# The opening of a hybrid gMLP and neighbourhood-attention layer: squares, normalisations and first modulations placed anew, identity products on TensorE

### What does this kernel compute?

```python
def rms_norm(x, g):
    y = x * lax.rsqrt(jnp.mean(x * x, axis=-1, keepdims=True) + EPS)
    return y * g

shift, scale, gate = jnp.split(jax.nn.silu(c) @ w_ada + b_ada, 3, axis=-1)
h = rms_norm(x, norm_g) * (1.0 + scale) + shift     # x: 4096 x 1024
z = h @ w_in                                        # w_in: 1024 x 3584
a_u, a_v, a_g, b_q, b_k, b_v, b_g = jnp.split(z, SPLIT_POINTS, axis=-1)
...
out_a = chunk_sgu(a_u, a_v, a_g, ...)               # gMLP gate over chunks of 128
out_b = neighborhood_attention(q, k, v, ck, cv, rpb) * jax.nn.silu(b_g)
x = x + gate * (jnp.concatenate([out_a, out_b], axis=-1) @ w_out)
```

### What does the change do?

The four squares all go to ScalarE, in order, and the four normalisations to VectorE. TensorE multiplies the identity with itself 24 times before the first transposes, 4 times after each of the first three tiles and 8 times after the first modulation; these results are not used. The first modulation is summed ahead of the last tile's transposes; the second and third move between the products of step 0. The load of the second modulation piece comes behind the first two weights, and the first weight is rounded and split earlier. Removed semaphores and two waits that only count otherwise are left out below.

```diff
--- before.py
+++ after.py
@@ -66,6 +66,7 @@
 
 
 B_MOD, QUADS = 4, 4
+WARM_UP, WARM_ON = 24, 4
 B_X = ((7, 1), (0, 5), (2, 3), (6, 1))
 B_RSTD = 4
 B_TURN = (1, 2, 3)
@@ -274,7 +273,7 @@
 
     def x_norm_count(t):
 
-        return (x1_normed, 1) if t == 1 else (x_normed, max(t, 1))
+        return x_normed, t + 1
 
     def taken(t, half):
@@ -282,10 +281,6 @@
         if t < 2:
             return x_taken_act, 2 * t + half + 1
         return (x_taken_dve, t - 1) if half else (x_taken_act, t + 3)
-
-    def x_square_count(t):
-
-        return t + 1 - (t >= 1) - (t >= 3)
 
     def normed_place(t):
         return (normed_first, normed_second, x_third, x_fourth)[t]
@@ -345,7 +340,7 @@
         def _(sp):
             def load_x(t):
                 if t >= FIRST + 2:
-                    sp.wait_ge(x_squared, x_square_count(t - 2))
+                    sp.wait_ge(x_squared, t - 1)
                 elif t >= FIRST:
                     sp.wait_ge(*x_norm_count(t - FIRST))
                 sp.dma_start(x_place(t)[:], x_d[t]).then_inc(x_arrived(t)[0], 16)
@@ -380,12 +375,11 @@
             for t in range(FIRST):
                 load_x(t)
             load_mod(0)
-            load_mod(1)
             for j in range(KT):
                 load_w(2 * j)
                 load_w(2 * j + 1)
-                if j + 2 < KT:
-                    load_mod(j + 2)
+                if j + 1 < KT:
+                    load_mod(j + 1)
 
             load_x(FIRST)
             load_columns(FIRST)
@@ -624,10 +618,10 @@
                 turn_heads(t, turn_bank(t))
 
 
-            pe.wait_ge(ident_ready, 1)
-            for t in range(FIRST):
-                for half in range(2):
-                    turn_x(t, half)
+            def warm(count, bank=B_X[FIRST - 1][0]):
+
+                for _ in range(count):
+                    nc.tensor.matmul(banks[:, bank, 0:P], ident[:], ident[:], start=True, stop=True)
 
             def sum_mods(j):
@@ -652,9 +646,17 @@
                                             start=True, stop=True)
                 last.then_inc(mods_turned, 1)
 
-            for j in range(2):
-                sum_mods(j)
-                turn_mods(j)
+            pe.wait_ge(ident_ready, 1)
+            warm(WARM_UP)
+            for t in range(FIRST - 1):
+                for half in range(2):
+                    turn_x(t, half)
+                warm(WARM_ON)
+            sum_mods(0)
+            for half in range(2):
+                turn_x(FIRST - 1, half)
+            turn_mods(0)
+            warm(2 * WARM_ON, B_X[0][0])
             for j in range(KT):
                 pe.wait_ge(w_split, 2 * j + 2)
                 pe.wait_ge(h_split, j + 1)
@@ -663,8 +665,17 @@
                         last = tile_product(t, bank, weights, j)
                         if j == KT - 1:
                             last.then_inc(done, 1)
-                    if j + 2 < KT:
-                        (sum_mods if weights is w_a else turn_mods)(j + 2)
+                        if j == 0 and weights is w_a:
+                            if t == 1:
+                                sum_mods(1)
+                            if t == 2:
+                                turn_mods(1)
+                        if j == 0 and weights is w_b and t == 1:
+                            sum_mods(2)
+                    if 0 < j < KT - 2 and weights is w_a:
+                        sum_mods(j + 2)
+                    if j < KT - 2 and weights is w_b:
+                        turn_mods(j + 2)
                     if j == KT - 1 and weights is w_a:
                         spread_rstd(FIRST)
@@ -912,15 +923,10 @@
 
             def square_x(t):
                 act.wait_ge(*x_arrived(t))
-                if t >= 2:
-                    act.wait_ge(x_squared, x_square_count(t) - 1)
+                if t:
+                    act.wait_ge(x_squared, t)
                 nc.scalar.activation(junk[:], x_place(t)[:], ACT.Square, accum_out=x_sumsq[:, t:t + 1]
                                      ).then_inc(x_squared, 1)
-
-            def norm_x(t):
-                act.wait_ge(x_rooted, t + 1)
-                nc.scalar.activation(normed_place(t)[:], x_place(t)[:], ACT.Copy, scale=x_rstd[:, t:t + 1]
-                                     ).then_inc(x_normed, 1)
 
             def take_mods(j):
                 act.wait_ge(mods_summed, j + 1)
@@ -999,23 +1005,23 @@
 
 
             tanh_cond()
-            square_x(0)
-            norm_x(0)
-            square_x(2)
-            norm_x(2)
-            take_x(0, 0)
-            norm_x(3)
-            take_x(0, 1)
-            take_x(1, 0)
-            take_x(1, 1)
+            for t in range(FIRST):
+                square_x(t)
+            for t in range(2):
+                for half in range(2):
+                    take_x(t, half)
+            take_mods(0)
             take_x(2, 0)
+            round_w(0)
             take_x(3, 0)
-            take_mods(0)
             make_first_h(0)
+            round_w(1)
             take_mods(1)
-            round_w(0)
-            round_w(1)
-            for j in range(1, KT):
+            for n in (2, 3):
+                round_w(n)
+            make_first_h(1)
+            take_mods(2)
+            for j in range(2, KT):
                 make_first_h(j)
                 round_w(2 * j)
                 round_w(2 * j + 1)
@@ -1175,10 +1181,7 @@
                                         ).then_inc(w_split, 1)
 
             def mean_x(t):
-                if t in (1, 3):
-                    dve.wait_ge(x_squared_dve, 1 + t // 2)
-                else:
-                    dve.wait_ge(x_squared, x_square_count(t))
+                dve.wait_ge(x_squared, t + 1)
                 nc.vector.tensor_scalar(x_meansq[:, t:t + 1], x_sumsq[:, t:t + 1], 1.0 / D, EPS,
                                         ALU.mult, ALU.add).then_inc(x_meaned, 1)
@@ -1262,13 +1265,10 @@
                 nc.vector.tensor_scalar(a_col[:, :, j], scale, scale1[:, j:j + 1],
                                         cols[:, C_NORM + j:C_NORM + j + 1], ALU.add, ALU.mult).then_inc(cols_made, 1)
 
-            def square_x(t):
-                dve.wait_ge(*x_arrived(t))
-                if t > 1:
-                    dve.wait_ge(x_squared_dve, 1)
-                nc.vector.tensor_tensor_reduce(
-                    out=square_out[:], in0=x_place(t)[:], in1=x_place(t)[:], scale=1.0, scalar=0.0, op0=ALU.mult,
-                    op1=ALU.add, accum_out=x_sumsq[:, t:t + 1]).then_inc(x_squared_dve, 1)
+            def norm_x(t):
+                dve.wait_ge(x_rooted, t + 1)
+                nc.vector.tensor_scalar(normed_place(t)[:], x_place(t)[:], x_rstd[:, t:t + 1], None, ALU.mult
+                                        ).then_inc(x_normed, 1)
 
 
             dve.wait_ge(cond_tanhed, 1)
@@ -1288,29 +1288,33 @@
                                     ).then_inc(consts_ready, 1)
 
             mean_x(0)
-            square_x(1)
             mean_x(1)
-            dve.wait_ge(x_rooted, 2)
-            nc.vector.tensor_scalar(normed_place(1)[:], x_place(1)[:], x_rstd[:, 1:2], None, ALU.mult
-                                    ).then_inc(x1_normed, 1)
-            mean_x(2)
-            square_x(3)
-            mean_x(3)
+            for t in range(FIRST):
+                norm_x(t)
+                if t + 2 < FIRST:
+                    mean_x(t + 2)
             take_x(2)
-            take_x(3)
             dve.wait_ge(consts_ready, 1)
             make_cols(0)
+            take_x(3)
+            split_w(0)
             for j in range(KT):
                 dve.wait_ge(h_rounded, j + 1)
                 own = slice(0, FIRST * P)
                 nc.vector.tensor_tensor(act_lo[:, j, own], hf[j % 2][:, own], act_hi[:, j, own].bitcast(F32),
                                         ALU.subtract).then_inc(h_split, 1)
                 if j == 0:
+                    split_w(1)
                     make_cols(1)
-                split_w(2 * j)
-                split_w(2 * j + 1)
-                if 0 < j < KT - 1:
-                    make_cols(j + 1)
+                    split_w(2)
+                    split_w(3)
+                if j == 1:
+                    make_cols(2)
+                if j > 1:
+                    split_w(2 * j)
+                    split_w(2 * j + 1)
+                    if j + 1 < KT:
+                        make_cols(j + 1)
             mean_x(FIRST)
             mean_x(FIRST + 1)
             sum_heads(0)
```

More of the change, by code:

```diff
@@ L160, in build_program @@
     gate_bc = sb("gate_bc", [P, D])
-    square_out = gate_bc
     (*w_mod, xn_T), (k_T,) = overlay(
@@ L228, in build_program @@
     x_squared, x_meaned, x_rooted, x_normed = sem("x_squared"), sem("x_meaned"), sem("x_rooted"), sem("x_normed")
-    x_squared_dve, x1_normed = sem("x_squared_dve"), sem("x1_normed")
     columns_in, rstd_spread = sem("x_columns_in"), sem("x_rstd_spread")
@@ L409, in _ @@
```

(2 more changed lines are left out.)

### What did one profiled run look like?

How to read it: one execution, slowest core, us unless ns; L and a number is a source line. 1 busy time by engine, 2 the same in 40 slices (tenths; PEclk the granted TensorE clock), 3 DMA queues, 4 the chain that set the end, 5 groups by cost and what they waited for, 6 DMA issues and landing times.

```text
span 403.1 us, 5972 instructions; the slowest of 8 cores (399.4 to 403.1 us)
## 1 busy us (share of the span) xinstructions
PE 372.1 (92%) x2166; PEld 305.9 (76%) x2166; DVE 226.4 (56%) x491; ACT 192.0 (48%) x386; POOL 89.8 (22%) x84
## 2 busy tenths in 40 slices
PE   0879999999999999996999999997799989999996
PEld 0647677888888888885788888886688878888784
DVE  2342424787768543889515774255586677421654
ACT  3643536585546344456425723255586566511400
POOL 4200000340222110151350620017344356000000
PEclk9969999999999999999899999999899999999999
DMA  7998754477776809814799236133457753320322
GB/s 215 319 336 241 233 157 121 147 147 183 179 169 121 197 6 251 262 58 157 177 230 328 78 113 186 28 100 115 146 160 207 226 163 116 107 107 0 106 104 104
DMA packets 41729, 64.49 MB, mean 160 GB/s; under 512 B 17668, under 2 KB 22276, under 8 KB 40676
## 3 DMA queue, kind: packets, MB, share of 16 engines
q1 hardware_dynamic: 41700, 64.12, 56.2%
HBM read 57.29 MB, written 7.01 MB: 160 GB/s over the span
## 4 chain that ended last, share of the span: by engine, by line
PE 67%; issue 14%; POOL 7%; DVE 5%; ACT 5%; DMA 2%; SPq 0%; POOLq 0%; DVEq 0%; ACTq 0%
PE banks L311 19%; PE banks L313 19%; PE banks L312 19%; POOL bias L568 5%; PE banks L825 2%; PE banks L803 2%; DVE w_a L1174 2%; PE banks L641 2%; DVE q L1252 1%; DMA x_t<-x_rows 1%; DMA w_raw<-weights 1%; PE banks L614 1%; ACT q L997 1%; PE banks L765 1%; POOL branch L577 1%
## 5 line engine op out<-in xcount | busy, mean ns | idle before, releaser
L311 PE MATMUL banks<-w_a,act_hi 128*128 128x512 f32 x160 | 64.7, 404 | 2.1 <-DVE w_b L1174 1.7
L313 PE MATMUL banks<-w_a,act_lo 128*128 128x512 f32 x160 | 63.4, 396 | 0.0
L312 PE MATMUL banks<-w_a,act_hi 128*128 128x512 f32 x160 | 63.3, 395 | 0.0
L911 ACT ACTIVATE w_a<-w_raw 128x512 fp32r<-128x512 f32 x64 | 38.4, 625 | 50.0 <-DMA w_raw<-weights 41.8
L1174 DVE TENSOR_TENSOR w_a<-w_raw,w_a 128x512 fp32r<-128x512 f32 x56 | 38.7, 716 | 26.8 <-ACT w_a L911 26.7
L568 POOL TENSOR_TENSOR bias<-mask,bias 128x440 f32<-128x440 f32 x32 | 36.9, 1164 | 33.4 <-DMA bias<-bias_tables 33.4
L311 PE MATMUL banks<-act_hi,w_a 128*128 128x512 f32 x96 | 38.8, 404 | 2.3 <-DVE w_a L1174 2.3
L1113 ACT ACTIVATE scores<-scores,least 128x696 f32<-128x696 f32 x32 | 28.0, 876 | 24.9 <-DVE least L1457 24.7
L313 PE MATMUL banks<-act_hi,w_a 128*128 128x512 f32 x96 | 38.1, 397 | 0.0
L312 PE MATMUL banks<-act_lo,w_a 128*128 128x512 f32 x96 | 38.0, 396 | 0.0
L311 PEld LDWEIGHTS banks<-w_a,act_hi 128*128 128x128 f32 x160 | 30.6, 191 | 8.9 <-DVE w_b L1174 1.8
(11 more groups left out here) (136 smaller groups left out, 715.5 us busy)
## 6 DMA issues: line engine op xcount, KB each, us to landing
w_raw<-weights SPq DMA_DIRECT2D x72, 256.0 KB, 4.1
w_mod<-w_mod SPq DMA_DIRECT2D x8, 1024.0 KB, 9.0
bias<-bias_tables SPq DMA_DIRECT2D x32, 220.0 KB, 3.6
x_t<-x_rows SPq DMA_DIRECT2D x8, 512.0 KB, 5.7
w_gate<-w_gate SPq DMA_DIRECT2D x8, 512.0 KB, 5.1
x_cols<-x_columns SPq DMA_DIRECT2D x6, 512.0 KB, 6.9
v_win<-v_rows SPq DMA_DIRECT2D x12, 240.0 KB, 4.3
v_rows<-v_sb SPq DMA_DIRECT2D x32, 80.0 KB
```

The costliest lines, as they stand in the source:

```text
L311: nc.tensor.matmul(bank, left[0], right[0], start=first, stop=False)
L312: nc.tensor.matmul(bank, left[0], right[1], start=False, stop=False)
L313: return nc.tensor.matmul(bank, left[1], right[0], start=False, stop=last)
L911: nc.scalar.activation(w_slot(n)[:, 0, :], raw[n % RAW][:], ACT.Copy).then_inc(w_hi, 1)
```

### What were the times without the change?

| what | before |
|---|---|
| median of 3 runs | 406.44 us (405.67 to 423.16) |
| the profiled execution's own time | 404.88 us |
| span of the slowest core in it | 403.1 us (cores: 399.4 to 403.1) |
| TensorE matmul busy | 372.1 us, 92% of the span |
| VectorE, ScalarE, GpSimd busy | 226.4, 192.0, 89.8 us |
| chain that ended last | TensorE 67%, issue 14%, GpSimd 7%, VectorE 5%, ScalarE 5%, DMA 2% |
| granted TensorE clock by slices of 10.1 us | 0.9 or more in all but the third, which has 0.6 |

### What was predicted before the run?

The prediction took a serial chain to bound the opening and never-idle TensorE the rest. Earlier first product 2.5 plus clock 2.5 minus moved modulations 1.3 gave 3.7 us saved: 402.5 us, range 399.5 to 405.5.

### Faster or slower?

About level: a run takes 0.47% less time than it did.

The changed kernel takes 403.83 us (median of 20 runs, 401.86 to 408.05), the kernel before 406.09 us in the same series. The ratio is 0.9953 with a 95% interval of 0.9935 to 0.9971: a gain of half a per cent, 2.3 us by the medians, clear of the noise and well inside 2%. Some executions of either kernel run in a slower state, with the cores of one die at a lower granted clock; the ratios and mean spans here leave them out, the medians do not.

A forecast was written before the change was run, and what follows sets the result against it.

The forecast's parts named there:

- First product at 21.5 us, 2.5 us earlier: Opening: reordered squares, normalisations and modulations were to start TensorE's first product at 21.5 us instead of 23.96, 2.5 us earlier.
- identity products between the tiles as the delay: Opening: identity products between the transposes were to delay them by about 2 us, counted against the earlier first product.
- 0.8 as the forecast read it from core 0: Opening: the last tile's normalisation, at 14.72 us on core 0, was to start near 13.9 us, when that tile is in.
- The clock, 2.5 us: Opening: identity products were to fill TensorE's mostly idle stretch and keep full clock, saving about 2.5 us.
- twelve slow products: Opening of the kernel before: first twelve matmuls took 0.43 us each, later ones 0.23, about 2.5 us lost.
- chance of seven in ten: Opening: full clock expected about seven times in ten; with a cold start only about 1.2 us saved in all.
- The moved modulations, 1.3 us back: First step: doing the two modulations moved behind the first products was to cost some 1.3 us.
- What the beginning saves should be kept to the end: Behind the first product: eight steps of 6.5 us follow without idling, so the opening's saving should last to the end.
- TensorE never idle behind the first product: Rest of the kernel: TensorE was taken to be never idle once the first product starts, at 23.96 us before the change.
- The two terms that were too large: Opening: the earlier first product, 2.5 us, and the clock held at full speed, 2.5 us.

### Why the prediction had the right time, by the wrong parts

The forecast was 402.5 us, a gain of 3.7, and the kernel took 403.83 us, a gain of 2.3. The time lay in the range. The parts of the sum did not come out.

**The main cause of the gain is the identity products on TensorE.** Put into the kernel before by themselves, with its old order, they gave a ratio of 0.9964 (0.9944 to 0.9984) and took 2.1 us off the mean span of a core (from its first to its last instruction, over all cores and runs). In the profile of that kernel 0.4 us of the gain lie in the opening and 0.7 us behind the last transposes of the attention; the rest is not located. The whole change took off 2.2 us. The new order by itself gave 0.9987 (0.9967 to 1.0007), no gain that can be told from none in the time of the slowest core, though it took 1.3 us off the mean span; so the two do not add up, and what they share is not shown. The identity products work by more than the clock in the opening, which was all that the forecast gave them.

**"First product at 21.5 us, 2.5 us earlier": mis-sized.** It was 1.5 us earlier (22.7 and 22.5 us as means over eight cores, in two profiles). The forecast had named identity products between the tiles as the delay, about 2 us. Without those twelve the first product came at 22.66 us, no earlier: they cost some 0.3 us where the clock holds, and without them it fell among the first tiles on four of eight cores (with them on seven of 40). The delay is another: the first modulation, 1.0 us long, stands ahead of the last tile's transposes, and where no identity products fill the time it waits for its weights, on five of eight cores. The last tile, whose normalisation starts 0.4 us earlier (14.16 instead of 14.58 us, as means over the eight cores) and not 0.8 as the forecast read it from core 0, waits behind it. No run puts the first modulation back behind that tile.

**"The clock, 2.5 us": mis-sized.** Products at half clock in the opening fell from 9 to 2 per core, of 0.20 us excess each: 1.4 us. The forecast had read twelve slow products from core 0, which had the most; the mean was 9. Its chance of seven in ten that the clock would hold was too high: in two profiles of after it never fell in the opening on seven of sixteen cores; on the other nine it fell at or just behind the last pause of 2.2 us, on two of these among the first tiles as well. That this pause does it was shown by filling it with nine more identity products: no product of the opening ran at half clock on any core, and the eight steps end 0.8 us earlier. The slowest core hardly gained by that: on it the clock fell earlier, behind a pause of 2.5 us that follows the first 24 identity products. On pairs of cores of after that start together such a fall makes the first product 1.6 us later.

**"The moved modulations, 1.3 us back": right in kind, too small.** From the first product to the end of step 0, the first of the eight, a core at full clock took 7.81 us instead of 6.15, 1.66 us more for the one modulation that is new in that step. So 1.5 us of earlier start are spent in step 0. That is why the order alone ended the eight steps only 0.4 us earlier.

The opening thus gave 1.0 us where 3.7 were forecast (the first transposes of keys, behind the eight steps, start at 79.4 instead of 80.4 us).

**"What the beginning saves should be kept to the end": kept, but it was not all.** The step that failed is this silence on the rest of the kernel: the sum gives it nothing, and without a reason. Behind the last transposes of the attention 45.7 and 46.1 us became 45.1, a gain of 0.8 us with unchanged code. In the kernel before, a transfer of instructions (some 16 KB, from 0.28 MB in 17 transfers) falls on the load of the last four weights on every core, and TensorE waits for those weights on four of eight cores in the first profile and on seven in the second, 0.2 to 1.1 us. The identity products make TensorE's program longer and so move that transfer. As many short products at the very start, which left the opening as it was, moved it too, brought the stretch to 45.3 us and took 0.9 us off the mean span. Twenty short ones more in the changed kernel, 256 records of loads and matmuls in all, put the transfer back on all cores and the stretch back to 45.7 us. This part of the gain is an accident of length.

**Near 190 us the cause stays open.** The forecast had TensorE never idle behind the first product. But it stands still for 1.6 to 2.7 us there, waiting for split weights, in both kernels, and behind this pause the clock falls on some cores: on 13 of 16 in two profiles of before, on 3 of 16 of after, with pauses of the same lengths. The page of before showed it, by a slice of 0.8 from 191.5 to 201.5 us. From the last query transposes to the first product of the second stage behind them it then takes 15.9 us instead of 14.1 (core 0 before and after). The fall also came on 6 of 8 cores in the kernel with the early short products, whose opening is that of before, on none in the changed kernel with twenty more, but on 6 of 8 in the changed kernel without the twelve between the tiles, on 4 of 8 with the pause filled, on 4 of 8 with the identity products alone and on 2 of 8 with the order alone. It is not tied to the clock of the opening by these numbers, and it is no even chance over the two kernels either. Over all runs the mean granted clock differs less (0.984 before, 0.990 after) than in the two pairs of profiles (0.983 and 0.984 against 0.991), so part of it is a matter of the executions that were profiled.

The two terms that were too large and the two gains that nobody had counted nearly cancel: that the time came so near the forecast is luck. A range that holds a time does not show that the sum was understood.

### What carries over to other kernels?

Work taken out of the way to the first product is not saved if it comes back between the products: count it there at the engine's price (here 1.66 us), and count ahead of it what then stands first in line and whose data must have landed. Where TensorE must wait, fill the whole wait up to the next real work; one pause of 2.2 us left open cost 0.8 us of the gain. When the metric is the slowest core, look at that core: here it was one on which the clock fell behind another open pause, the first one, in each profile with all the identity products. When a change alters the number of instructions of an engine, compare the last stage and the transfers of the instruction queue too, before a gain is given to what the change was for.

### What did the runs show of the hardware?

- Instructions are loaded while the kernel runs, in transfers of about 16 KB (0.28 MB in 17 on one queue, and 18 in every kernel with more instructions on TensorE, so that it seems to be TensorE's). One that falls on a load of four weight blocks which TensorE awaits makes that load land later: the last block 6.9 us after the first issue as the mean of 32 core traces, against 5.6 us in 48 without it.
- The granted clock reads 1.00 from 10.4 to 14.4 us of before (core 0), but the first eight transposes, which start there, took 1.94 us and the last eight 1.04. By these durations TensorE began at half clock, 1.2 GHz; the trace has no record of the clock before 16 us, and the column shows 1.00 where it has none. With 24 identity products ahead of them, the first eight transposes took 1.09 to 1.11 us on all cores of the first profile of after. The Trainium skill, "TensorE: Matmul & The Clock Gate", Part 1 on the HAM clock gate, says that "the default state is throttled, and activity releases the throttle". The trace agrees by those durations, 1.94 us without earlier work and 1.04 us after it:

```profile
10.48 1.94 PE L591 MATMUL banks<-ident,normed_first 128*128 128x128 f32 x8 [10.48 <-ACT normed_first L922]
...
16.07 1.04 PE L591 MATMUL banks<-ident,x_fourth 128*128 128x128 f32 x8
```

- A fall of the clock at a pause of some 2 us comes on some cores of one execution and not on others, with the same program: in two profiles of after on four and on five of eight cores at or just behind the last pause of the opening, 2.2 us long on all of them.
